# Layer norms with the mean's product in two parts, separate statistics, a later weight split, and betas in column quarters

### What does this kernel compute?

```python
mix = jnp.einsum("bsd,de->bse", merged, w_out[l])
x = layer_norm(DEEPNORM_ALPHA * x + mix, ln1_g[l], ln1_b[l])
h = jnp.square(jax.nn.relu(jnp.einsum("bsd,df->bsf", x, w_ff1[l])))
ff = jnp.einsum("bsf,fd->bsd", h, w_ff2[l])
x = layer_norm(DEEPNORM_ALPHA * x + ff, ln2_g[l], ln2_b[l])
...
h = rmsnorm(x, norm1_w)
proj = h @ w_in          # with the 8 columns of b_a and a_a in it
...
return rmsnorm(x, final_norm_w)
```

### What was edited?

In a layer norm, `means` becomes two accumulated products: the sum of the first seven tiles, and the eighth tile itself. The mean per token (`lnmean`) and the mean of squares (`lnstat`) are two separate groups of small products, each with its own part on VectorE. The next weight's split and low part move from the start of the norm into its loop, behind the fifth tile. The high part of a normed tile is made straight from the normed tile, with scale and bias in one ScalarE operation (for the second norm with the following RMS gain multiplied in, `gains`); the scaled fp32 tile (`affine`) and the low part come after it. The first three panels run their high-part products of a step one step ahead of their low-part products. Of the `idle` products 2, 2 and 4 become 0, 1 and 1. The betas take the fp32 tiles and fp32 weights scaled by the RMS gain: eight products, the weights padded to 32 columns, each in one of four column quarters of the array, in two batches; `baturn` adds up the quarters. In the final norm the last square is accumulated by TensorE in place of an addition on VectorE, and the `idle` products 2 and 2 become 0 and 1.

```diff
+    g[:, G_ID, 64:72] = (p % 32) == np.arange(8)[None, :]
...
+        for step in range(many + 1 if apart else 0):
+            for n in ns:
+                if step < many:
+                    do("mmhigh", n, step)
+            for n in ns:
+                if step > 0:
+                    do("mmlow", n, step - 1)
...
-    def layer_norm(norm, piece):
-        do("idle", "means", norm, 2)
+    def layer_norm(norm, high, low):
         do("means", norm)
         do("centre", norm, 0)
-        ready_weights(st["taken"] + HL)
+        do("lnmean", norm)
         do("centre", norm, 1)
-        low_weights()
         do("lnstat", norm)
-        do("idle", "lnrows", norm, 2)
+        do("idle", "lnrows", norm, 1)
         do("lnrows", norm)
-        do("idle", "normed", norm, 4)
-        do("centre", norm, 2)
-        do("centre", norm, 3)
-        do("normed", norm, 0)
-        do("affine", norm, 0)
-        do("normed", norm, 1)
+        do("idle", "normed", norm, 1)
+        for i in (2, 3):
+            do("centre", norm, i)
+        for i in (0, 1):
+            do("normed", norm, i)
+            do(high, i)
         for i in range(8):
             if i < 4:
                 do("centre", norm, 4 + i)
             if i < 6:
                 do("normed", norm, i + 2)
-            do(piece, i)
-            if i < 7:
-                do("affine", norm, i + 1)
-            if piece == "splitx2":
+            do("affine", norm, i)
+            if i < 6:
+                do(high, i + 2)
+            if norm == 1:
                 do("sum", 2, i)
+            do(low, i)
+            if i == 4:
+                ready_weights(st["taken"] + HL)
+                low_weights()
...
-    for k in range(4):
-        do("betas", k)
+    do("betas", 0)
     do("rmsrows", 2)
-    for k in range(4, 8):
-        do("betas", k)
+    do("betas", 1)
...
-    do("idle", "rmsstat", 4, 2)
     do("rmsstat", 4)
-    do("idle", "rmsrows", 4, 2)
+    do("idle", "rmsrows", 4, 1)
...
+                elif what == "mmhigh":
...
+                    mm(bank("panel", n), hi, features(name, j, k)[0], k == 0, False)
+                    w.wait_ge(*low_part(n))
+                    mm(bank("panel", n), lo, features(name, j, k)[0], False, False)
...
+                elif what == "mmlow":
...
+                    m = mm(bank("panel", n), Whi[:, n % HL, 128 * k:128 * k + 128], features(name, j, k)[1], False, last)
...
                 elif what == "means":
                     norm, = i
+                    w.wait_ge(SG["sum1"], 7 * norm + 6)
+                    bank_free("means", norm)
+                    mm(bank("means", norm), mean_m, F(SUM1), True, False)
+                    w.wait_ge(*summed(norm, 7))
+                    mm(bank("means", norm), mean_m, sum_src(norm, 7), False, True).then_inc(SG["p_norm"], 1)
+
+                elif what == "lnmean":
+                    norm, = i
                     w.wait_ge(SG["sum1"], 7 * (norm + 1))
-                    bank_free("means", norm)
-                    mm(bank("means", norm), mean_m, F(SUM1)).then_inc(SG["p_norm"], 1)
+                    bank_free("lnmean", norm)
+                    for t, s in tiles4():
+                        x = mm(bank("lnmean", norm)[:, t:t + 1], F(SUM1_ALL)[:, s], mean_m[:, 0:1])
+                    x.then_inc(SG["p_norm"], 1)
...
-                    for m, src in enumerate((SUM2, SUM1)):
-                        for t, s in tiles4():
-                            x = mm(b[:, 4 * m + t:4 * m + t + 1], F(src)[:, s], mean_m[:, 0:1])
+                    for t, s in tiles4():
+                        x = mm(b[:, t:t + 1], F(SUM2)[:, s], mean_m[:, 0:1])
...
-                    b = bank("babank")[0:8, :]
-                    hi, lo = R(16)[:, 8 * k:8 * k + 8], R(17)[:, 8 * k:8 * k + 8]
-                    xh, xl = features("w_in_2", 0, k)
-                    mm(b, lo, xh, k == 0, False)
-                    mm(b, hi, xl, False, False)
-                    mm(b, hi, xh, False, k == 7).then_inc(SG["betas"], 1)
+                    w.wait_ge(SG["affine"], at("affine", 1, 4 * q + 3))
+                    for k in range(4 * q, 4 * q + 4):
+                        g = slice(32 * (k % 4), 32 * (k % 4) + 32)
+                        m = mm(bank("babank")[g, :], F(WBA)[:, 32 * k:32 * k + 32], F(k), q == 0, q == 1)
+                    m.then_inc(SG["betas"], 1)
...
-                    act(R(16 + 2 * j), F(j)).then_inc(SG["y_hi"], 1)
+                    w.wait_ge(SG["normed"], at("normed", 0, j))
+                    act(R(16 + 2 * j), F(j), ACT.Identity, bias=col("ln1_b", j), scale=col("ln1_g", j)).then_inc(SG["y_hi"], 1)
```

More of the change, by code:

```diff
@@ L212, in project, with project_first @@
         return n
-    def project_first(names, skew=0, between=(), lows=None):
+    def project_first(names, skew=0, between=(), lows=None, apart=False):
         ns = [take(*x) for x in names]
@@ L218, in project_first @@
         many = steps_of(names[0][0])
-        for step in range(many + skew * (len(ns) - 1)):
+        for step in range(many + 1 if apart else 0):
[5 more added lines that the diff above has]
+                    do("mmlow", n, step - 1)
+        for step in range(0 if apart else many + skew * (len(ns) - 1)):
             for j, n in enumerate(ns):
@@ L393, in layer_norm @@
                 do("normed", norm, i + 2)
-            do(piece, i)
-            if i < 7:
-                do("affine", norm, i + 1)
-            if piece == "splitx2":
+            do("affine", norm, i)
+            if i < 6:
+                do(high, i + 2)
+            if norm == 1:
                 do("sum", 2, i)
+            do(low, i)
+            if i == 4:
+                ready_weights(st["taken"] + HL)
+                low_weights()
     residual("w_o", "mixed", 0)
-    layer_norm(0, "splity")
-    first = project_first([("w_ff1", i) for i in range(3)])
+    layer_norm(0, "splity", "lowy")
+    first = project_first([("w_ff1", i) for i in range(3)], apart=True)
     for kind, i in FF1:
@@ L418, in order_of_work @@
     do("stripd")
-    layer_norm(1, "splitx2")
+    do("gains")
+    layer_norm(1, "splitx2", "lowx2")
     do("ring", "P", (0, 1, 2, 4))
     do("ring", "O", (6,))
-    project_first([("w_in_2", 4 + i) for i in range(3)])
+    project_first([("w_in_2", 4 + i) for i in range(3)], apart=True)
     do("wba")
@@ L666 @@
         "rest": ("angle",), "lambda": ("lam_sums",), "subln": ("sub",), "halfgate": ("half",),
-        "convw": ("cw",), "baf": ("baf",), "baturn": ("ba",), "wba": ("wba_lo",), ("gates2", 0): ("bet", "absal"),
+        "convw": ("cw",), "gains": ("gains",), "baf": ("baf",), "baturn": ("ba",), "wba": ("wba",), ("gates2", 0): ("bet", "absal"),
         ("gates2", 1): ("w1",), ("gates2", 3): ("gg",), ("gates2", 4): ("gs",), ("gates2", 5): ("kend_arg",),
@@ L671 @@
     "a_small": {
-        "cos": ("cos",), "sin": ("sin",), "lambda": ("lam_exp",), "wba": ("wba_hi",),
+        "cos": ("cos",), "sin": ("sin",), "lambda": ("lam_exp",),
         ("gates2", 0): ("bet_tanh", "ea"), ("gates2", 1): ("e1",), ("gates2", 2): ("ln1p",),
@@ L676 @@
     "p_norm": {
-        "means": ("means",), "lnstat": ("lnstat",), "lnrows": ("lnrows",), "rmsstat": ("rmsstat",),
+        "means": ("means",), "lnmean": ("lnmean",), "lnstat": ("lnstat",), "lnrows": ("lnrows",), "rmsstat": ("rmsstat",),
         "rmsrows": ("rmsrows",), ("rmsrows", 4): ("rmsrows", "rowcopy"),
@@ L680 @@
     "v_norm": {
-        "lnstat": ("lnv", "lnvar"), "rmsstat": ("rmsv", "rmsr"),
+        "lnmean": ("lnmu",), "lnstat": ("lnv", "lnvar"), "rmsstat": ("rmsv", "rmsr"),
     },
@@ L796 @@
 JUNK = 31
-SUM1, SUM2, SQ = 22, 23, 24
+SUM1, SUM2, SQ, SUM1_ALL = 22, 23, 24, 27
 RELU, SQUARE = 28, 31
@@ L813 @@
                   ("w1", 16), ("gg", 16), ("ngc", 16), ("gam", 16), ("kend", 16), ("gend", 32), ("ea", 4), ("tmp1", 16),
-                  ("gs", 64), ("nf", 1)):
+                  ("gs", 64), ("nf", 1), ("gains", 16)):
     SM[_name] = _at
@@ L964, in parts_of @@
             if name == "w_ff1":
-                return (SG["y_hi"], at("splity", k)), (SG["y_lo"], at("splity", k))
+                return (SG["y_hi"], at("splity", k)), (SG["y_lo"], at("lowy", k))
             if name == "w_ff2":
@@ L969, in parts_of @@
             if name == "w_in_2":
-                return (SG["x2_hi"], at("splitx2", k)), (SG["x2_lo"], at("splitx2", k))
+                return (SG["x2_hi"], at("splitx2", k)), (SG["x2_lo"], at("lowx2", k))
             if name == "w_o_2":
@@ L1043, in let_go @@
                 return [sig("rows", *item)]
+            if kind == "lnmean":
+                return [sig("lnmu", *item)]
             if kind == "lnstat":
@@ L1194, in tensor_engine @@
                         m.then_inc(SG["panel"], 1)
+                elif what == "mmhigh":
+                    n, k = i
+                    name, j = PANELS[n]
+                    w.wait_ge(SG["w_hi"], n + 1)
+                    if k == 0:
```

(93 more changed lines are left out.)

### What did one profiled run look like?

How to read it: one execution, slowest core, us unless ns; L and a number is a source line. 1 busy time by engine, 2 the same in 40 slices (tenths; PEclk the granted TensorE clock), 3 DMA queues, 4 the chain that set the end, 5 groups by cost and what they waited for, 6 DMA issues and landing times.

```text
span 1497.5 us, 20087 instructions
## 1 busy us (share of the span) xinstructions
PE 1464.2 (98%) x7944; PEld 1165.7 (78%) x7944; DVE 819.4 (55%) x1437; ACT 608.6 (41%) x1119; POOL 135.1 (9%) x112
## 2 busy tenths in 40 slices
PE   7999999999999999999999999899999999999997
PEld 6776677787778888888877777687778888888886
DVE  4544455556664343434477766755654763664463
ACT  4544445542353231323355654224543442342233
POOL 0011100012200000000120000510020110110012
PEclk9999999999999999999999999999999999999999
DMA  6222121113223222222232222000232322222221
GB/s 247 82 87 85 66 71 61 67 57 112 99 71 105 93 99 99 98 99 88 96 129 96 85 71 71 30 31 15 71 100 83 107 105 98 99 94 103 81 74 57
DMA packets 39693, 130.38 MB, mean 87 GB/s; under 512 B 4656, under 2 KB 4912, under 8 KB 39600
## 3 DMA queue, kind: packets, MB, share of 16 engines
q1 hardware_dynamic: 39600, 129.09, 25.0%
HBM read 124.88 MB, written 4.19 MB: 86 GB/s over the span
## 4 chain that ended last, share of the span: by engine, by line
PE 88%; DVE 5%; ACT 3%; issue 2%; DMA 1%; POOL 1%; SPq 0%; POOLq 0%; DVEq 0%; ACTq 0%
PE bank L1161 85%; PE bank L1164 3%; ACT Fm L1501 2%; DVE Fm L1840 1%; DVE Wlo L1832 1%; DVE Fm L1931 1%; ACT Whi L1501 1%; DVE Fm L1832 1%; POOL Fm L2391 0%; DMA Wraw<-in_w_in_dram 0%; DMA Fm<-in_relb_dram 0%; DVE sm L1836 0%; ACT Xr L1501 0%; DVE sm L1840 0%; ACT L1501 0%
## 5 line engine op out<-in xcount | busy, mean ns | idle before, releaser
L1161 PE MATMUL bank<-Rm,Whi 128*128 128x512 f32 x2816 | 870.6, 390 | 0.0
L1161 PEld LDWEIGHTS bank<-Rm,Whi 128*128 128x128 f32 x2816 | 529.5, 188 | 108.3 <-issue 0.7
L1161 PE MATMUL bank<-Rm,Wlo 128*128 128x512 f32 x1408 | 564.1, 401 | 12.1 <-ACT Rm L1501 7.5
L1832 DVE TENSOR_TENSOR Wlo<-Wraw,Whi 128x1024 fp32r<-128x1024 f32 (+1 forms) x224 | 282.3, 1263 | 169.8 <-ACT Whi L1501 169.3
L1161 PEld LDWEIGHTS bank<-Rm,Wlo 128*128 128x128 f32 x1408 | 264.8, 188 | 74.6 <-issue 19.2
L1501 ACT ACTIVATE Whi<-Wraw 128x1024 fp32r<-128x1024 f32 (+1 forms) x224 | 232.6, 1042 | 214.2 <-PE bank L1161 206.7
L1161 PE MATMUL bank<-Xr,Whi 128*128 128x512 f32 x736 | 226.7, 389 | 0.0
L2391 POOL TENSOR_TENSOR Fm<-Fm 128x512 f32<-128x512 f32 (+1 forms) x94 | 126.5, 1353 | 929.6 <-ACT Fm L1501 496.8
L1501 ACT ACTIVATE Fm<-bank 128x512 f32<-128x512 f32 (+4 forms) x223 | 95.7, 456 | 173.9 <-PE bank L1161 116.7
L1161 PEld LDWEIGHTS bank<-Xr,Whi 128*128 128x128 f32 x736 | 138.2, 188 | 28.7
L1832 DVE TENSOR_TENSOR Fm<-Fm,bank 128x512 f32<-128x512 f32 (+1 forms) x138 | 78.8, 602 | 129.9 <-PE bank L1161 129.9
(11 more groups left out here) (97 smaller groups left out, 755.9 us busy)
## 6 DMA issues: line engine op xcount, KB each, us to landing
Wraw<-in_w_in_dram SPq DMA_DIRECT2D x68, 512.0 KB, 3.2
Wraw<-in_w_ff_dram SPq DMA_DIRECT2D x64, 512.0 KB, 3.2
Wraw<-in_w_up_dram SPq DMA_DIRECT2D x44, 512.0 KB, 3.2
Wraw<-in_w_o_dram SPq DMA_DIRECT2D x16, 512.0 KB, 3.2
Wraw<-in_w_down_dram SPq DMA_DIRECT2D x16, 512.0 KB, 3.2
Wraw<-in_w_ab_dram SPq DMA_DIRECT2D x8, 512.0 KB, 3.2
Wraw<-in_w_down_end_dram SPq DMA_DIRECT2D x8, 384.0 KB, 2.9
Fm<-in_x_dram SPq DMA_DIRECT2D x8, 256.0 KB, 6.4
```

The lines of the kernel that those rows point to most:

```text
L1161: return e.matmul(o, l, r, start=first, stop=last)
L1832: return e.tensor_tensor(o, x, y, op)
```

### How fast was the old version?

| what | value |
|---|---|
| median of 3 runs | 1501.75 us (1499.83 to 1502.73) |
| profiled execution's own time | 1499.33 us |
| its span | 1497.5 us |
| mean granted TensorE clock | 0.998 |
| TensorE busy | 1464.2 us (98%) |
| VectorE busy | 819.4 us (55%) |
| ScalarE busy | 608.6 us (41%) |
| TensorE's share of the chain that ended last | 88% |
| first layer norm | about 406 to 417 us |
| second layer norm | about 765 to 776 us |
| first RMS norm with the betas | about 792 to 801 us |
| final RMS norm and stores | from about 1483 us |

### Faster or slower?

New time over old: 0.9981, so close to no change.

| kernel | median us | runs | ratio to before, 95% interval |
|---|---|---|---|
| before | 1503.13 | 20 | |
| changed | 1500.36 | 20 | 0.9981 [0.9974, 0.9987] |

The account below looks back on a forecast made before the run. TensorE, busy 98% of the span, was taken to bound the kernel. First norm 3.0, second norm 2.4, betas 3.0 and end 1.5 sum to 9.9 us: 1501.75 becomes 1492 us, expected range 1488 to 1497.

Parts of the forecast that it names:

- The two norms: From the last real product before each layer norm to the next layer's first product: a shorter chain, 3.0 us at the first.
- 0.7 us forecast for the mean: First norm: the mean no longer waits for a VectorE addition of about 0.7 us before 407.70.
- 0.6 for the statistics: First norm: the weight's low part (1.22 us) leaves VectorE while the statistics wait for it, worth about 0.6 us.
- 1.7 for the first product: First norm: one activation of 0.81 us replaces affine, high part and low part of 2.50 us, saving 1.7.
- At the second norm I take 2.4: Second norm: gain 2.4 us, as ScalarE's squares and weight split should make the statistics product behind the panels a little late.
- The betas: Behind the second norm's panels: 24 products (5.9 us) become 8 in overlapping column quarters, 2 to 3.5 us, saving 3.
- The end: End of the kernel: one VectorE addition and one filler of 0.98 us leave the chain, 1.5 us.
- The way to the other side: Behind each norm: fewer fillers halve the clock for 16 us of panels, costing 32 us, 1524 us; slower given 0.04.

### Why the prediction missed

The prediction was 1492 us from 1501.75, a gain of 9.9 us, with 1488 to 1497 as its range. Measured were 1500.36 us against 1503.13 for the kernel before, a gain of 2.8 us. The direction was right, the size was not.

**The main cause.** The change won 6.4 us at its two layer norms and lost 4.7 of them in the three panels behind the second norm, which took 21.18 us where they had taken 16.50. TensorE waited there for low parts, 1.39, 0.30 and 1.62 us, and 3.3 of the 4.7 us are these waits. (Counted from start to start of its products, which at full speed follow each other every 0.23 us, the three places cost 1.55, 0.45 and 1.92 us, and the last three products, partly at the low clock, 0.45 us more: 4.4 us.) The new order put the next weight's high part (1.04 us on ScalarE) and low part (1.48 us on VectorE) into the middle of the loop over tiles, and the last tile's low part behind an addition that waits for GpSimd. With these two items moved, and nothing else, the panels took 17.48 us. Moving the split alone gave 2.78 us and turning the order of low part and addition alone gave 1.25.

Term by term, forecast against measured gain: first norm 3.0 and 3.2, second norm with its panels 2.4 and -1.5, betas 3.0 and 0.9, end 1.5 and 0.0, and -0.5 for the products that turn the betas, for which the forecast had no term. That is 9.9 us against 2.1 us in these two profiles.

**The two norms (3.0 us each forecast before any penalty): right.** 10.93 us became 7.70, and 10.98 became 7.84. The parts fit roughly as well at the first: 0.7 us forecast for the mean, 0.6 for the statistics and 1.7 for the first product, and 0.73, 0.96 and 1.54 measured.

**"At the second norm I take 2.4": the step that failed.** The prediction saw that ScalarE also makes squares and a weight split there, and took 0.6 us off. It measured 4.7. The error was to look for the cost in the last statistic and not in the pace: with high part, square and affine ScalarE needs 1.94 us a tile at best, and with its waits for VectorE it took 2.14 us over the first four tiles, while the panels take one every 2.04 us. A loop without slack has no room for an item of 1 us on one engine followed by 1.5 us on the next, on whose results the same loop hangs. At the first norm, without the squares and GpSimd's sums, ScalarE took 1.77 us a tile over the first four, less than the 2.04 us, and the same split in the same place cost nothing: its panels took 16.42 us, before 16.41.

**The betas (5.9 us to some 3, a saving of 3.0): the mechanism was right, the saving was 0.9.** At full clock one half of the betas takes 1.06 us instead of 2.93. Even in the changed kernel the two halves, from start to start, went from 5.64 to 2.85 us. But the statistics and rows around them went from 2.30 to 4.19 us, mostly because TensorE ran at the 1.2 GHz level for 6.8 us after it had stood empty. With the weight split and the low part moved and the scaling of the betas' weights put ahead of the panels, the stretch took 5.01 us at full clock against 7.94 before: 2.9 us, what was forecast. The weights' scaling behind the weights' low parts on VectorE was missed altogether; it makes a wait of 1.55 us as soon as TensorE comes in time.

**The end (1.5 us): 0.0 in the changed kernel's profile.** There TensorE's clock read 0.50 for 3.4 us from 1485.9 us on, and the products that spread the last factor took 2.82 us instead of 1.95. Of the seven profiles with these instructions at the end, three had the clock at 1.00 there and took 13.2 us, against 14.83 before; four had it at 0.50 and took 14.7 to 14.9 us. The 1.6 us are there when the clock is.

**The way to the other side.** The prediction named a falling clock, gave it 16 us behind each norm and a price of 32 us. The clock did fall, but not at the layer norms, where fewer fillers cost nothing: it fell behind the waits, for 6.8 us. It also fell in the final norm, in the four profiles of seven above, and there the change had taken 3 of 4 fillers out. No run put those back, so whether they held the clock at 1.00 there is open. The fall should have been priced small and likely, not large and unlikely. That the empty TensorE is the cause before the betas was shown by filling it: two products with no use (1.96 us) put into the wait of 1.55 us before the betas kept the clock at 1.00 and made the stretch 1.4 us shorter.

**What stays open.** Why the clock falls in some executions at about 366, 960 or 1045 us, which is in untouched work. It fell at 366 us, for 3.4 us, in the changed kernel's profile and not in the one of before, which is part of the 2.74 us by which that profile reached the first norm later. What share of the penalty in the panels comes from GpSimd's additions, beside which VectorE's low parts took up to 1.51 us instead of 0.75, was not tested either.

### What carries over to other kernels?

When a stage is shortened, work out the pace of the loop that feeds what comes next, engine by engine, against the pace at which TensorE eats: here 1.77 us against 2.04 at the first norm, where the moved weight split cost nothing, and 2.14 us against 2.04 at the second, where it did. Background work such as weight splits should go into a loop that has a lead over its consumer by then, not into one that has none. And look one wait further: behind a wait that is cured may stand the next one that it hid (here 1.55 us, of which 0.47 had shown), and on TensorE each may cost twice, once as itself and once through the clock.

### What did the runs show of the hardware?

- Four column quarters of the array work side by side. Eight records of 512 columns in full fp32, in products 32 columns wide, took 1.06 us; at the 0.49 us of a full-width record they would take 3.9, so they ran 3.7 times as fast. The half-array products of the kernel before had shown 0.28 us a record. The Trainium skill, "TensorE: Matmul & The Clock Gate", section "Part 3: Packing small matmuls — row/col tiling", says that products whose outputs lie in different groups of 32 partitions run at once, and gives 2.38 times for three of them. This trace agrees that they overlap, with 3.7 times for four.
- Waits of TensorE of 0.93 us (first product behind each norm) or of 0.54, 0.32 and 0.59 us in a row (the same with the betas' weights also scaled early) left the granted clock at 1.00. After 1.39, 0.30 and 1.62 us (changed kernel), or 0.53 and 1.55 (the weight split moved behind the eighth tile and the low part ahead of the addition), it read 0.50, for 6.8 us in the first and 3.4 us in the second.
- At the low clock the same work took 1.94 us instead of 1.06 (half the betas), 1.70 instead of 0.95 (statistics) and 2.08 instead of 1.16 (rows).
- Products with no use can pay for themselves: two of them (1.96 us) in a wait of 1.55 us made the stretch around it 5.78 us instead of 7.16.
- VectorE's low part of a tile (two inputs, 128x512) took 0.75 us beside an idle GpSimd and 1.18 to 1.51 us when it overlapped an addition on GpSimd by 0.6 us or more; its subtractions from a TensorE result took 0.68 us either way. That is how the traces of the changed kernel and the one with both moves read; no run takes GpSimd's work away.
